# A bidirectional scan with its state's part added in PSUM: queries weighted by GpSimd, two update spaces, side work over other steps

**Profiler page.** One profiled execution on the slowest core, in us unless ns is written; L12 is line 12 of the kernel. 1 busy time (PEld: TensorE's weight loads), 2 busy tenths in 40 slices (PEclk: granted clock), 3 DMA queues, 4 the chain that ended last, 5 costly groups with the idle time before them and its releaser, 6 DMA issues.

```text
span 1835.0 us, 21024 instructions
## 1 busy us (share of the span) xinstructions
PE 1752.4 (96%) x8312; PEld 1420.1 (77%) x8312; DVE 1015.4 (55%) x1292; ACT 621.9 (34%) x802; POOL 398.5 (22%) x230
## 2 busy tenths in 40 slices
PE   7999999999999999998899999999999999789997
PEld 5888887887788888887788766777787777667885
DVE  5443344434577776677585655234563477787223
ACT  5110012224555665556512200000033666662002
POOL 3223332332211011110032222222233000003330
PEclk9999999999999999999999999999999999899998
DMA  5021131141010111110522211121123102136112
GB/s 203 35 69 69 46 135 38 46 164 43 24 35 1 35 35 36 35 36 1 195 87 100 72 35 35 64 75 67 38 97 121 58 24 92 63 110 230 47 35 92
DMA packets 38065, 129.46 MB, mean 71 GB/s; under 512 B 5220, under 2 KB 5604, under 8 KB 37712
## 3 DMA queue, kind: packets, MB, share of 16 engines
q1 hardware_dynamic: 37968, 128.12, 19.7%
HBM read 96.42 MB, written 31.56 MB: 70 GB/s over the span
## 4 chain that ended last, share of the span: by engine, by line
PE 79%; DVE 15%; ACT 4%; issue 1%; DMA 1%; SPq 0%; DVEq 0%; POOL 0%; ACTq 0%; POOLq 0%
PE pair L691 45%; PE pair L888 6%; PE pair L941 5%; PE aux L916 3%; PE pair L929 3%; PE pair L1155 2%; PE aux L1169 2%; DVE pt_lo L1635 2%; PE aux L1051 1%; PE pair L757 1%; DVE stat_b L1849 1%; PE pair L702 1%; DVE o_lo L1635 1%; PE aux L1102 1%; PE pair L1141 1%
## 5 line engine op out<-in xcount | busy, mean ns | idle before, releaser
L645 POOL CAST w_hi<-w_raw 128x1024 fp32r<-128x1024 f32 x107 | 116.7, 1090 | 1269.7 <-issue 1268.6
L691 PE MATMUL pair<-op_hi,w_hi 128*128 128x512 f32 x992 | 313.4, 397 | 11.4 <-DVE op_lo L1640 11.4
L691 PE MATMUL pair<-op_lo,w_hi 128*128 128x512 f32 x992 | 306.7, 391 | 0.0
L691 PE MATMUL pair<-op_hi,w_lo 128*128 128x512 f32 x992 | 306.6, 391 | 0.0
L647 POOL TENSOR_TENSOR w_lo<-w_raw,w_hi 128x1024 fp32r<-128x1024 f32 x107 | 269.2, 2516 | 8.6
L691 PEld LDWEIGHTS pair<-op_hi,w_hi 128*128 128x128 f32 x992 | 185.6, 188 | 60.4 <-issue 21.6
L691 PEld LDWEIGHTS pair<-op_lo,w_hi 128*128 128x128 f32 x992 | 186.9, 188 | 39.2
L691 PEld LDWEIGHTS pair<-op_hi,w_lo 128*128 128x128 f32 x992 | 186.9, 188 | 39.0
L1635 DVE TENSOR_TENSOR pt_lo<-pair,pt_hi 128x1024 fp32r<-128x1024 f32 x64 | 78.4, 1225 | 93.6 <-ACT pt_hi L1385 91.7
L1385 ACT ACTIVATE pt_hi<-pair 128x1024 fp32r<-128x1024 f32 x64 | 65.7, 1026 | 163.2 <-PE pair L929 81.8
L888 PE MATMUL pair<-opb_hi,w_hi 128*128 128x512 f32 x256 | 100.4, 392 | 0.0
(11 more groups left out here) (341 smaller groups left out, 3069.1 us busy)
## 6 DMA issues: line engine op xcount, KB each, us to landing
w_raw<-weight_units SPq DMA_DIRECT2D x107, 512.0 KB, 3.9
xf<-y_dram SPq DMA_DIRECT2D x12, 512.0 KB, 4.6
xa<-x_t SPq DMA_DIRECT2D x8, 512.0 KB, 8.7
x_dram<-xa SPq DMA_DIRECT2D x8, 512.0 KB, 6.1
xc<-x_dram SPq DMA_DIRECT2D x8, 512.0 KB, 6.5
x_dram<-xc SPq DMA_DIRECT2D x8, 512.0 KB, 2.9
y_dram<-y_d SPq DMA_DIRECT2D x8, 512.0 KB, 2.7
mz_dram<-y_d SPq DMA_DIRECT2D x8, 512.0 KB, 2.9
```

What stands on the lines that cost most here:

```text
L645: pool.tensor_copy(w_hi[:, u % 2, :], w_raw[:, u % 3, :]).then_inc(w_hi_done, 1)
L691: mm = pe.matmul(acc[:, cols], w, x[:, kx, cols], start=(first and k == 0 and n == 0), stop=(last and k == KT - 1 and n == 2))
```

**Old kernel.**

| what | value |
| --- | --- |
| time, median of three (lowest, highest) | 1836.63 us (1836.05, 1840.26) |
| the profiled execution: time, span | 1836.77 us, 1835.0 us |
| busy TensorE matmul / weight load | 1752.4 us (96%) / 1420.1 us (77%) |
| busy VectorE / ScalarE / GpSimd | 1015.4 us (55%) / 621.9 us (34%) / 398.5 us (22%) |
| chain that ended last | TensorE 79%, VectorE 15%, ScalarE 4%, DMA 1% |
| mean granted clock of TensorE | 0.988 |

**Task.**

```python
def step(carry, xs):
    C, n, m = carry
    qj, kj, vj, ij, fj = xs
    ...
    s = jnp.einsum('bhtd,bhsd->bhts', qj, kj) * jnp.exp(log_D - m_t[..., None])
    num = jnp.einsum('bhts,bhse->bhte', s, vj) + inter_w[..., None] * jnp.einsum('bhtd,bhde->bhte', qj, C)
    den = jnp.sum(s, axis=-1) + inter_w * jnp.einsum('bhtd,bhd->bht', qj, n)
    h = num / jnp.maximum(jnp.abs(den), jnp.exp(-m_t))[..., None]
    ...
    C_new = decay[..., None, None] * C + jnp.einsum('bhs,bhsd,bhse->bhde', ws, kj, vj)
    n_new = decay[..., None] * n + jnp.einsum('bhs,bhsd->bhd', ws, kj)
```

**Patch.**

1. The weight per position of the state's part (t_row) is also sent to DRAM (gr_dram) and loaded back to all partitions (g_rep), by halves of a head. GpSimd multiplies the queries of each chunk by it (cq).
2. TensorE multiplies cq by the state into the same PSUM columns as the inner part (start=False). VectorE no longer adds into num_a; ScalarE copies the sum, where it used to copy the inner part one step ahead.
3. The update of direction 0 goes to aux, that of direction 1 to pair[1], so an update waits for the state two steps back, and not one.
4. Side work is placed at other steps: projections one step later, scores in two halves, score weighting at steps 9 and 10, decays over more steps; head 2's statistics are taken during the last head; the last head's first eight divisions are made by ScalarE.
5. Behind the scan two low parts are made after the last gate, not before it.

```diff
+        cq = nc.alloc_sbuf_tensor_at("cq", [P, 2, NDIR, 2, P], F32, offset=at[0] + 4 * KT * P)
...
+        def updates(d):
+            return pair[1][:, :] if d else aux[:, S:2 * S]
...
-        SCORES_AT = 8
-        DECAY_AT = {1: (0, 3), 2: (3, 6), 3: (6, 9), 4: (9, 12), 5: (12, 15), 6: (15, 16)}
+        PREP_FROM = 1
+        SCORES_AT = {7: (0, 4), 8: (4, 8)}
+        WEIGH_AT = (9, 10)
+        DECAY_AT = [{3: (0, 3), 4: (3, 6), 5: (6, 8), 6: (8, 10), 7: (10, 12), 8: (12, 14), 9: (14, 16)}] + \
+            [{1: (0, 3), 2: (3, 6), 3: (6, 8), 4: (8, 10), 5: (10, 12), 6: (12, 14), 7: (14, 16)}] * LAST
-        FACTOR_AT = [7] * LAST + [2]
-        LN_AT = [{8: (0, 1, 2), 9: (3, 4, 5), 10: (6, 7)}] * LAST + [{4: (0, 1, 2), 5: (3, 4, 5), 6: (6, 7)}]
-        SKIP_AT = [(10, 11)] * LAST + [(6, 7)]
-        TURN_AT = [(11, 13)] * LAST + [(7, 9)]
-        SHIFT_AT = [8] * LAST + [3]
-        GAIN_AT = [(12, 14)] * LAST + [(8, 10)]
-        EARLY_HI = {0: 0, 1: 1, 8: 2, 9: 3, 13: 4, 14: 5}
+        FACTOR_AT = [7] * LAST + [5]
+        SHIFT_AT = [8] * LAST + [6]
+        LN_AT = [{8: (0, 1, 2), 9: (3, 4, 5), 10: (6, 7)}] * LAST + [{7: (0, 1, 2), 8: (3, 4, 5), 9: (6, 7)}]
+        SKIP_AT = [(10, 11)] * LAST + [(9, 10)]
+        TURN_AT = [(12, 14)] * LAST + [(11, 13)]
+        GAIN_AT = [(13, 15)] * LAST + [(12, 14)]
+        EARLY_HI = {0: 0, 1: 1, 11: 2, 12: 3, 14: 4, 15: 5}
...
+            def load_rows(h, half):
+                if h >= 1:
+                    sp.wait_ge(cq_ready, NDIR * ((CH - 1) * (h - 1) + (CH // 2 - 1 if half == 0 else CH - 1)))
+                for d in range(NDIR):
+                    cols = slice(0, HALF) if half == d else slice(HALF, S)
+                    sp.dma_start(g_rep[:, d, cols], gr_dram[MH * d + h:MH * d + h + 1, cols]
+                                 .broadcast_to([P, HALF])).then_inc(gr_loaded[half], 16)
...
+            def scaled(h, n, d):
+                c = n if d == 0 else CH - 1 - n
+                cols = slice(c * P, (c + 1) * P)
+                if n in (1, CH // 2):
+                    half = n // (CH // 2)
+                    pool.wait_ge(gr_loaded[half], 16 * NDIR * (h + 1))
+                if n >= 3:
+                    pool.wait_ge(ab_done, sums_before(h, n - 2, d) + 1)
+                elif h >= 1:
+                    pool.wait_ge(ab_done, sums_before(h - 1, CH - n, d) + 1)
+                pool.tensor_tensor(cq[:, n % 2, d, :, :], c_rows[:, 2 * h:2 * h + 2, cols],
+                                   g_rep[:, d, cols].unsqueeze(1).broadcast_to([P, 2, P]),
+                                   ALU.mult).then_inc(cq_ready, 1)
...
                     if n >= 1:
                         pe.wait_ge(state_ready, NDIR * ((CH - 1) * h + n - 1) + d + 1)
-                        if ks > NDIR + 1:
-                            pe.wait_ge(num_done, ks - NDIR - 1)
+                        pe.wait_ge(cq_ready, NDIR * ((CH - 1) * h + n - 1) + d + 1)
                         for i in range(2):
-                            mm = pe.matmul(pair[1][:, d * HALF:d * HALF + VE],
-                                           c_rows[:, 2 * h + i, c * P:(c + 1) * P], state[:, d, i, :],
-                                           start=(i == 0), stop=(i == 1))
-                        mm.then_inc(b_done, 1)
+                            mm = pe.matmul(pair[0][:, d * HALF:d * HALF + VE], cq[:, n % 2, d, i, :],
+                                           state[:, d, i, :], start=False, stop=(i == 1))
+                        mm.then_inc(ab_done, 1)
...
-                        if ks >= 1:
-                            pe.wait_ge(state_ready, ks)
+                        if ks >= 2:
+                            pe.wait_ge(state_ready, ks - 1)
                         for i in range(2):
-                            o = aux[:, 2 * HALF + i * HALF:2 * HALF + i * HALF + VE]
+                            o = updates(d)[:, i * HALF:i * HALF + VE]
...
+            def divide_last(n, d):
+                c = n if d == 0 else CH - 1 - n
+                act.wait_ge(den_ready, CH * LAST + n + 1)
+                link(act.activation(h_tok[LAST][:, c, :], num_a[:, n % 2, d, 0:MD], ACT.Copy,
+                                    scale=small[:, n % 2, 1, d:d + 1]))
+                signal(h_done)
...
-                dve.wait_ge(acp_ready, g + 1)
-                num = num_a[:, n % 2, d, :]
-                if n >= 1:
-                    dve.wait_ge(b_done, ks - 1)
-                    link(dve.scalar_tensor_tensor(out=num, in0=pair[1][:, d * HALF:d * HALF + VE],
-                                                scalar=g_tok[:, c, 8 + r:9 + r], in1=num,
-                                                op0=ALU.mult, op1=ALU.add), num_done)
...
-                    if h >= LAST - 1:
-                        statistics(h, c, n == CH - 1 and d == 1)
+                if h == LAST:
+                    statistics(h, c, n == CH - 1 and d == 1)
...
             dve.wait_ge(ln_done, MH)
-            for k in range(10, 12):
-                y_low(k)
             for i in range(2):
                 out_gate(LAST, i)
-            for k in range(12, 16):
+            for k in range(10, 16):
                 y_low(k)
```

More of the change, by code:

```diff
@@ L111, in build @@
         bm_dram = dram("bm_dram", [2 * MH, S])
+        gr_dram = dram("gr_dram", [2 * MH, S])
         decay_dram = dram("decay_dram", [2 * MH, CH])
@@ L235, in build @@
         k_w = keep("k_w", [P, 2, NDIR, MD])
+        g_rep = keep("g_rep", [P, NDIR, S])
         assert at[0] <= op_start + 4 * S * (2 * KT - 2)
@@ L250, in build @@
         e_pair = keep("e_pair", [P, MH, CH, NDIR])
-        small = keep("small", [P, 2, NDIR])
+        small = keep("small", [P, 2, 2, NDIR])
         bn6 = keep("bn6", [P, CH, 6])
@@ L348, in build @@
         st_done, e_ready, wt_made = sem("st_done"), sem("e_ready"), sem("wt_made")
-        a_done, b_done = sem("a_done"), sem("b_done")
+        ab_done = sem("ab_done")
+        cq_ready, gr_loaded = sem("cq_ready"), [sem(f"gr_loaded{i}") for i in range(2)]
+        den_ready = sem("den_ready")
         kw_ready, upd_done, state_ready, acp_ready, h_done = (
@@ L353, in build @@
         bn_ready, rh_ready, ln_done, ht_done = sem("bn_ready"), sem("rh_ready"), sem("ln_done"), sem("ht_done")
-        bd_made, m_done, num_done, shift_ready, skip_ready = (
-            sem("bd_made"), sem("m_done"), sem("num_done"), sem("shift_ready"), sem("skip_ready"))
+        bd_made, m_done, shift_ready, skip_ready = (
+            sem("bd_made"), sem("m_done"), sem("shift_ready"), sem("skip_ready"))
         mz_in = [sem(f"mz_in{i}") for i in range(2)]
@@ L407, in prep_bank, with sums_before @@
             return pair[0][:, :] if n == 5 else aux[:, S:2 * S]
[L409 to L410 removed]
+        PREP_FROM = 1
+        SCORES_AT = {7: (0, 4), 8: (4, 8)}
+        WEIGH_AT = (9, 10)
         LAST = MH - 1
+        DECAY_AT = [{3: (0, 3), 4: (3, 6), 5: (6, 8), 6: (8, 10), 7: (10, 12), 8: (12, 14), 9: (14, 16)}] + \
+            [{1: (0, 3), 2: (3, 6), 3: (6, 8), 4: (8, 10), 5: (10, 12), 6: (12, 14), 7: (14, 16)}] * LAST
         STATS_AT = {0: (0, 1), 1: (2,), 2: (3,), 3: (4, 5), 4: (6, 7)}
[L414 to L420 removed]
+        FACTOR_AT = [7] * LAST + [5]
[5 more added lines that the diff above has]
+        EARLY_HI = {0: 0, 1: 1, 11: 2, 12: 3, 14: 4, 15: 5}
+        def sums_before(h, n, d):
+            return NDIR * CH * h + NDIR * n + d
         ROWS_AT = 2
@@ L556, in _ @@
                                          row[32 * d:32 * d + MH, :]).then_inc(g_moved, 16)
+                        sp.dma_start(gr_dram[MH * d:MH * d + MH, :],
+                                     t_row[32 * d:32 * d + MH, :]).then_inc(g_moved, 16)
                         sp.dma_start(decay_dram[MH * d:MH * d + MH, :],
                                      dec_row[32 * d:32 * d + MH, :]).then_inc(g_moved, 16)
-                if t == KT - 3:
-                    sp.wait_ge(g_moved, 16 * 12)
+                if t == KT - 4:
+                    sp.wait_ge(g_moved, 16 * 14)
                     sp.dma_start(decay_b[:, :, :].rearrange("p r c -> p (r c)"),
@@ L573, in _ @@
             sp.wait_ge(mz_stored[1], 16 * KT // 2)
-            load_mz(0)
-            for h in range(1, MH):
-                load_bm(h)
+            def load_rows(h, half):
[5 more added lines that the diff above has]
+                                 .broadcast_to([P, HALF])).then_inc(gr_loaded[half], 16)
+            load_rows(0, 0)
+            load_mz(0)
+            load_rows(0, 1)
+            load_bm(1)
+            load_rows(1, 0)
+            load_bm(2)
+            load_rows(1, 1)
+            load_rows(2, 0)
+            load_bm(3)
             def store_head(h):
@@ L585, in _ @@
                 load_y("y3", k, xf, KT)
+            load_rows(2, 1)
             store_head(0)
+            load_rows(3, 0)
             sp.wait_ge(wt_made, NDIR * MH)
@@ L594, in _ @@
                 load_y("y3", k, xf, KT)
```

(111 more changed lines are left out.)

5 lines of the change are left out of this document (1 added, 4 removed).

**After the run.** The edit hardly moved the run time (-0.41%).

The changed kernel took 1829.40 us (median of 12 runs, 1827.51 to 1835.63), the kernel before on the same chips 1837.07 us (12 runs, 1835.98 to 1844.84). The ratio is 0.9959 with a 95% interval of 0.9946 to 0.9972: 7.7 us less, where 25 us less was forecast. The profiled execution took 1833.25 us, span 1831.2 us.

A forecast was written before the change was run, and what follows sets the result against it. The scan, about 205 us, was taken as TensorE's 169 us of work plus 36 us of waits, mostly on VectorE's chain. Heads give 23 us, behind the scan perhaps 2: about 25 less, 1812 us, range 1802 to 1824.

The forecast's parts named there:

- VectorE is relieved: In the scan: the addition into num_a leaves VectorE, 0.49 us in 56 steps, 27 us; eight last-head divisions move to ScalarE.
- The step that failed: In the scan: heads of 50, 50, 57, 45 us fall to 46, 48, 49, 39, so 23 us less.
- The second update space: In the scan: it takes away each update's wait for the state, 0.75 us long.
- Bursts on ScalarE: In the scan: 1 to 5 us per head left over, as copies now wait for the state's part.
- The strongest rival: Scan: GpSimd products over 3 us each or blocking VectorE, 56 steps wait 0.6 us more, about 1870 us; slower 0.03.
- Behind the scan: After the scan: two low parts move behind out_last, which ends VectorE's chain near 1670 us; perhaps 2 us more.

**Why the prediction was wrong.**

The prediction was 1812 us (range 1802 to 1824), the kernel took 1829.4 us.

**The main cause.** The measured gain of 7.7 us hardly comes from the redesigned scan, but from a shift of work ahead of it. In the change the first head's sixteen exponentials on ScalarE (6.9 us) and the load of what they need run one unit of the linear layer earlier; these lines of the change are not in the excerpt of the diff. So the exponentials no longer stand in front of the copies that the first head's preparation waits for. TensorE's wait for these copies fell from 3.8 to 0.2 us, and sixteen of its instructions behind it, which had run at a granted clock of 0.50, took 2.05 instead of 3.54 us at 1.00: the preparation fell from 17.9 to 12.8 us. This shift alone, made in the kernel before, gave the same 12.8 us, and 1830.35 us with the same ratio as the whole change, 0.9959 (0.9946 to 0.9972). The scan took 199.3 us before and 199.6 us after. The forecast had no term for the preparation and didn't name the shift: its sum starts at the first inner product. That the kernel became faster at all, as forecast, was luck.

**VectorE is relieved: right, but too large.** The forecast took 27 us of additions to the numerator from VectorE, and eight divisions (0.35 us each) beside them. VectorE's busy time in the scan fell from 149.3 to 128.5 us, 20.8 us. A part was eaten by GpSimd: with its 56 products made one column wide, VectorE was busy 6.0 us less. The products themselves were priced well (0.7 us forecast, 0.745 measured), and TensorE never waited for one.

**The step that failed: that a head shrinks to TensorE's own work plus 1 to 5 us once VectorE has less to do.** The forecast said 46, 48, 49 and 39 us for the four heads. From the first state of one head to that of the next the changed kernel took 46.4, 55.0 and 51.4 us, and from there to VectorE's last statistics 47.1 us; the kernel before took 48.8, 51.4, 56.1 and 46.0 us. Head 0 came out as said. Its sums were off as well: it set the waits at 36 us, as 205 us of scan less 169 us of TensorE's work, where the trace before has 21.5 us of waits up to the next layer's first product, less than the 23 us it took away; and its own four heads add up to 20 us less, not 23. The sums of busy time were compared, and not the places at which side work meets the recurrence.

Here each scan is cut in TensorE's waits and its own work, which is the rest. The last column says for how many us its granted clock was 0.50 instead of 1.00, summed over pieces of 0.5 us. Each row is one profiled execution.

| kernel | scan, us | waits | own work | at 0.50 |
| --- | --- | --- | --- | --- |
| before | 199.3 | 21.5 | 177.8 | 14 |
| changed | 199.6 | 23.7 | 175.9 | 3.5 |
| changed, GpSimd's products narrow | 197.9 | 20.8 | 177.1 | 7 |
| changed, ScalarE's side work cut | 193.3 | 17.1 | 176.2 | 7 |
| changed, gain first | 191.8 | 17.7 | 174.1 | 0 |
| changed, gain first and ScalarE cut | 185.9 | 12.9 | 173.0 | 1 |

The waits changed their cause and not their sum. The second update space did what was said of it: the updates' 12.3 us of waits for the state are gone, and the products with the state wait 3.8 us for it in their place. The larger part are two new waits:

1. *The gain behind the denominators.* The gain is a VectorE operation on the head before; it reads what TensorE's first turn of that head (its transposition back to rows) wrote, and the second turn, which writes to the same space, waits for it. During heads 1 and 2 it moved from an even to an odd step, where VectorE first makes the denominators of both directions and a division. TensorE waited 3.8 us in head 1 and 2.3 us in head 2, and the state's product behind the turn, its copy and the division waited with it. In neither place did VectorE wait for a copy in between: the time went into its own operations, in head 1 about 1.4 us of it because a mask on GpSimd stretched two of them. With the gain ahead of the denominators and all else as in the change, the scan took 191.8 us instead of 199.6, the kernel 1823.57 us; 6.0 us of that are waits and 1.8 us TensorE's own work, which ran at 1.00 where the changed kernel's had fallen to 0.50 behind the 3.8 us wait. With turns and gains back at their old steps it took 1822.30 us.
2. *Bursts on ScalarE.* ScalarE used to copy the inner part a step ahead; it now copies the sum, which exists only after the state's part. The room between that product and the next that overwrites the space is one step of TensorE, 2.17 us. Where three normalisations (1.87 us) stand ahead of a key weighting (0.51) and a copy (0.39), a step takes ScalarE 2.86 us, as its timeline in the changed kernel's head 1 shows:

```profile
1511.69 0.39 ACT L1633 ACTIVATE num_a<-pair 128x257 f32<-128x257 f32 x1
1512.11 1.86 ACT L1609 ACTIVATE h_tok<-h_tok,shift_h,rstd_h 128x256 f32<-128x256 f32 x3
1514.01 0.51 ACT L1573 ACTIVATE k_w<-k_tok,g_tok 128x256 f32<-128x256 f32 x1
1514.55 0.39 ACT L1633 ACTIVATE num_a<-pair 128x257 f32<-128x257 f32 x1
```

In the last head a division on ScalarE comes on top (0.51 us), and a high part in front of the last copy waits 2.5 us for its DMA, which is issued after a turn that now comes four steps later; TensorE waits 3.2 us for that copy. With the normalisation narrow and the factor's two table loads of 1.28 us gone in the first three heads, the scan took 193.3 us. The forecast named bursts on ScalarE and gave them, with everything else left over, too little.

Both together brought the scan to 185.9 us and the kernel to 1816.21 us, so they nearly add up (7.8 and 6.3 us singly, 13.7 together). The 3.2 us wait of the last head was in that run too (2.9 us). The forecast had the scan at some 176 us (199.3 less 23). Of the 10 us that are missing even then, about 4 are TensorE's own work, 173.0 us where the forecast had 169; the others are in the 12.9 us of waits, of which 3.1 us are still for the gain and 2.9 us for the last copy.

**The strongest rival, GpSimd's products slowing VectorE or costing far more: wrong in size.** With the products narrow the scan lost 1.7 us, its waits 2.9 us, and the kernel took 1829.10 us. The lengthening is real: the operation on two SBUF tiles of two columns took 289 ns on average beside the products and 186 without, the division with addition 555 and 504. The Trainium skill, "SBUF — State Buffer", section "Who interferes with whom", says that a VectorE instruction with two inputs in SBUF contends with a GpSimd instruction that reads SBUF, and one with at most one such input, outside the modes in which VectorE uses both port pairs, does not; the trace agrees, as the state's update, with one of its large inputs in PSUM, took 750 ns before and after.

**Behind the scan: the size as forecast, the reason wrong.** 2 us were forecast from two low parts that moved behind the last gate, and the stretch behind the scan fell from 199.7 to 197.6 us. But with this order undone it took 197.8 us: the wait for a high part (1.9 us) is only exchanged for waits for low parts (1.3 us). The 2.1 us are hardly more than this stretch varies by: with nothing edited behind the scan it took 198.4 us in the kernel before with the exponentials moved, and 196.1 us in the changed kernel with turns and gains at their old steps. VectorE was done with the scan 3.4 us after the next layer's first product, where it used to be 6.2 us; that this gave a part of the 2 us is argued, not shown.

**What to carry to other kernels.**

In a recurrence that runs on four engines, take the order of each engine's queue around every wait of the engine that sets the pace; a sum of busy time tells what is possible, not what comes. When a copy moves from the early part of a sum to its end, it loses a step of room, and every burst of side work in front of it has to fit into what is left. And price each moved line of a diff, also those ahead of the stretch that it is about: here two of them were worth 5.1 of the 7.7 us measured. Last, take the waits that can be saved from the rows of the waits themselves: 205 us less the work of one engine gave 36 us, the rows 21.5.

**What the runs showed of the hardware.**

GpSimd's two masks of 128x1024 (2.13 us together) stretched two-column operations of VectorE to 0.75 and 1.01 us, where the same operations take 0.16 and 0.19 us on average without GpSimd's products. With the products one column wide, the second one still took 0.94 us at the same place, so it is the mask that stretches it. Placed in front of a short chain on VectorE they cost that chain about 1.4 us, by an estimate from these four figures.

TensorE's granted clock is a part of the explanation, though not of the forecast. Its mean over the scan was 0.97 before and 0.99 after, with 2.4 GHz as 1.00. After the wait of 3.8 us in the preparation before it was 0.50, the level of 1.2 GHz, and sixteen instructions took 3.54 us; without that wait it was 1.00 and they took 2.05 us. In the changed kernel's scan it was 0.50 from 1531.5 to 1534.5 us, behind the 3.84 us wait for the gain, and 1.00 behind the wait of 2.31 us in head 2. So the removal of 3.6 us of waiting in the preparation gave back 5.1 us. Between the two scans it counts too: the changed one had about 10 us less at 0.50, an advantage of up to 5 us by an estimate from these rows, and was no shorter. Which of its other costs used that up, beside the 2.2 us more of waits, was not taken apart.
